# Packed products for two levels, sample rows turned in column groups, and other row-block chunks at the start

## The edit

- Levels 5 and 6: the decayed rows of the later halves are written side by side, and those of the earlier halves too, so that each head takes one 128x128 product for the two of before. The diagonal blocks of that product are copied out by plain copies (8 for level 5, 4 for level 6), where masked copies of whole banks stood. Two masks fewer are made.
- Sample rows of i, v and of the first three batches of the first block's output: four transposes of 8 columns, one behind the other in 8 partitions of the bank, become four products with the identity, each into its own 32 partitions of the bank (four column groups), at 128 columns. Four copies of 8x128 take them out, where one of 8x512 stood.
- Chunks at the start: seven (2, 2, 2, 2, 2, 3, 3 row blocks) for six (2, 2, 2, 2, 4, 4). The seventh takes its semaphores from a later use.
- Two products of constants before the wait for the logits, and two behind the counts of the routing chain.

```diff
 WARM_UP = 15
-CUTS = (0, 2, 4, 6, 8, 12, 16)
+CUTS = (0, 2, 4, 6, 8, 10, 13, 16)
 CHUNKS = len(CUTS) - 1
...
             return buf[:, :, 0:NP_].rearrange("p k (b w x) -> p k b w x", w=2, x=h)[:, :, :, side, :]
+        def packed(h, side):
+
+            if h < 32:
+                return halves(z, h, side)
+            return z[:, :, P * side:P * side + P].rearrange("p k (b x) -> p k b x", x=h)
+
         def total(buf, h, side):
...
         psum = [ctx.enter_context(nc.psum_tensor(f"bank{b}", [P, 512], F32)) for b in range(8)]
-        x_in = [sem(f"x_in{q}") for q in range(CHUNKS)]; side_in = sem("side_in"); par_in = sem("par_in"); ws_ready = sem("ws_ready"); ln1_in = sem("ln1_in"); router_in = sem("router_in")
+        x_in = [sem(f"x_in{q}") for q in range(CHUNKS - 1)]; side_in = sem("side_in"); par_in = sem("par_in"); ws_ready = sem("ws_ready"); ln1_in = sem("ln1_in"); router_in = sem("router_in")
         landed = [sem(f"landed{s}") for s in range(8)]
         w_used = sem("w_used"); once_in = {7: sem("once_in7"), 9: sem("once_in9")}
-        first_in = [sem(f"first_in{c}") for c in range(CHUNKS)]; first_hi = sem("first_hi"); first_lo = sem("first_lo")
+        x_in.append(once_in[7])
+        first_in = [sem(f"first_in{c}") for c in range(CHUNKS - 1)] + [once_in[9]]; first_hi = sem("first_hi"); first_lo = sem("first_lo")
         raw_in = [sem(f"raw_in{s}") for s in range(4)]; hi_ready = sem("hi_ready"); lo_ready = sem("lo_ready")
...
                                pattern=[[-1, P]], channel_multiplier=1)
-            for lv in range(7):
+            for lv in range(5):
                 h = 1 << lv
...
                     pe.wait_ge(evacuated, 3)
-                for tt in range(3):
-                    m = P if tt < 2 else NS
+                for tt in range(2):
                     for j in range(4):
-                        mm = pe.transpose(psum[4 + tt][0:m, P * j:P * (j + 1)], src[:, 4 * batch + j, P * tt:P * tt + m], ident[:, :])
+                        mm = pe.transpose(psum[4 + tt][:, P * j:P * (j + 1)], src[:, 4 * batch + j, P * tt:P * tt + P], ident[:, :])
                     mm.then_inc(done, 1)
+                for j in range(4):
+                    mm = pe.matmul(psum[6][32 * j:32 * j + NS, 0:P], src[:, 4 * batch + j, 2 * P:2 * P + NS], ident[:, :], start=True, stop=True)
+                mm.then_inc(done, 1)
             def level(lv):
...
                     pe.wait_ge(lvl_z, lv + 1)
-                if lv == 7:
+                if lv >= 5:
                     for h in range(H):
                         if h % 4 == 0:
-                            pe.wait_ge(lvl_cp, 4 * 7 + h // 4 + 1)
+                            pe.wait_ge(lvl_cp, 4 * lv + 2 * (h // 4) + (1 if lv == 5 else 2))
                         mm = pe.matmul(psum[4 + h // 4][:, P * (h % 4):P * (h % 4 + 1)], z[:, h, 0:P], z[:, h, P:2 * P], start=True, stop=True)
                         if h % 4 == 3:
-                            mm.then_inc(lvl_mm, 1)
+                            mm.then_inc(lvl_mm, 1 if lv == 7 else 2)
                     return
...
                 pe.wait_ge(lvl_cp, 4 * (3 if batch == 0 else 4))
-                for tt in range(3):
-                    m = P if tt < 2 else NS
+                for tt in range(2):
                     for j in range(4):
-                        mm = pe.transpose(psum[4 + tt][0:m, P * j:P * (j + 1)], vi[:, 4 * batch + j, P * tt:P * tt + m], ident[:, :])
+                        mm = pe.transpose(psum[4 + tt][:, P * j:P * (j + 1)], vi[:, 4 * batch + j, P * tt:P * tt + P], ident[:, :])
                     mm.then_inc(v_tr, 1)
+                for j in range(4):
+                    mm = pe.matmul(psum[6][32 * j:32 * j + NS, 0:P], vi[:, 4 * batch + j, 2 * P:2 * P + NS], ident[:, :], start=True, stop=True)
+                mm.then_inc(v_tr, 1)
             def side(n):
...
                     for j in js:
-                        mm = pe.transpose(psum[4 + tt][0:m, P * j:P * (j + 1)], xt[:, 4 * batch + j, P * tt:P * tt + m], ident[:, :])
+                        if tt == 2 and batch < 3:
+                            mm = pe.matmul(psum[6][32 * j:32 * j + NS, 0:P], xt[:, 4 * batch + j, 2 * P:2 * P + NS], ident[:, :], start=True, stop=True)
+                        else:
+                            mm = pe.transpose(psum[4 + tt][0:m, P * j:P * (j + 1)], xt[:, 4 * batch + j, P * tt:P * tt + m], ident[:, :])
                     if done:
...
             raw_logits(3).then_inc(raw_mm, 1)
+            def fill(times):
+
+                for _ in range(times):
+                    pe.matmul(psum[1][:, 0:P], ones[:, :], ones[:, :], start=True, stop=True)
+
+            fill(2)
             pe.wait_ge(raw_ev, 1)
...
             mm.then_inc(lg_mm, 1)
-            for _ in range(KEEP_WARM):
-                pe.matmul(psum[1][:, 0:P], ones[:, :], ones[:, :], start=True, stop=True)
+            fill(KEEP_WARM)
             pe.wait_ge(sel_ready, 1)
...
             mm.then_inc(count_mm, 1)
+            fill(2)
             def gather_part(p, r):
...
                 if first and m in once:
-                    pe.wait_ge(once_in[m], 16)
+                    pe.wait_ge(once_in[m], 32)
                     return once[m]
...
                 h = 1 << lv
-                act.activation(halves(z, h, 1), halves(pcum, h, 1), ACT.Exp).then_inc(lvl_exp, 1)
-                act.activation(halves(z, h, 0), halves(scum, h, 0), ACT.Exp).then_inc(lvl_exp, 1)
+                act.activation(packed(h, 1), halves(pcum, h, 1), ACT.Exp).then_inc(lvl_exp, 1)
+                act.activation(packed(h, 0), halves(scum, h, 0), ACT.Exp).then_inc(lvl_exp, 1)
             func = {"q": ACT.Silu, "i": ACT.Copy, "v": ACT.Gelu_apprx_tanh, "u": ACT.Gelu_apprx_tanh, "g": ACT.Silu,
...
             def evac_tm(tr, ev, dst, batch):
-                for tt in range(3):
-                    m = P if tt < 2 else NS
+                for tt in range(2):
                     dve.wait_ge(tr, 3 * batch + tt + 1)
-                    dve.tensor_copy(dst[0:m, tt, 512 * batch:512 * batch + 512], psum[4 + tt][0:m, :]).then_inc(ev, 1)
+                    dve.tensor_copy(dst[:, tt, 512 * batch:512 * batch + 512], psum[4 + tt][:, :]).then_inc(ev, 1)
+                dve.wait_ge(tr, 3 * batch + 3)
+                for j in range(4):
+                    at_col = 512 * batch + P * j
+                    ins = dve.tensor_copy(dst[0:NS, 2, at_col:at_col + P], psum[6][32 * j:32 * j + NS, 0:P])
+                ins.then_inc(ev, 1)
             def copies(lv):
...
                         dve.tensor_copy(scx[:, 4 * r:4 * r + 4, :], psum[4 + r][:, :].rearrange("p (h t) -> p h t", t=P)).then_inc(lvl_cp, 1)
+                    return
+                if lv >= 5:
+                    x = 1 << lv
+                    for r in range(2):
+                        dve.wait_ge(lvl_mm, 4 * (lv + 1) + 2 * r + 2)
+                        for n in range(P // x):
+                            tt, first = divmod(2 * x * n, P)
+                            ins = dve.tensor_copy(sc[first:first + x, 4 * r:4 * r + 4, tt, first + x:first + 2 * x],
+                                                  psum[4 + r][x * n:x * n + x, :].rearrange("p (h t) -> p h t", t=P)[:, :, x * n:x * n + x])
+                        ins.then_inc(lvl_cp, 2)
+                    dve.wait_ge(lvl_cp, 4 * (lv + 2))
                     return
...
                 dve.wait_ge(lvl_exp, 2 * lv + 2)
-                dve.tensor_tensor(halves(z, h, 1), halves(z, h, 1), halves(qf, h, 1), ALU.mult)
-                dve.tensor_tensor(halves(z, h, 0), halves(z, h, 0), halves(kf, h, 0), ALU.mult).then_inc(lvl_z, 1)
+                dve.tensor_tensor(packed(h, 1), packed(h, 1), halves(qf, h, 1), ALU.mult)
+                dve.tensor_tensor(packed(h, 0), packed(h, 0), halves(kf, h, 0), ALU.mult).then_inc(lvl_z, 1)
                 lo_to(n + 4)
...
             def h_tm(batch):
-                for tt in range(3):
-                    m = P if tt < 2 else NS
+                for tt in range(2):
                     dve.wait_ge(h_tr, 3 * batch + tt + 1)
-                    dve.bn_stats(stat[0:m, tt, batch, :], psum[4 + tt][0:m, :])
-                    dve.tensor_copy(in_four(x1[0:m, tt, 512 * batch:512 * batch + 512]), by_four(psum[4 + tt][0:m, :])).then_inc(h_ev, 1)
+                    dve.bn_stats(stat[:, tt, batch, :], psum[4 + tt][:, :])
+                    dve.tensor_copy(in_four(x1[:, tt, 512 * batch:512 * batch + 512]), by_four(psum[4 + tt][:, :])).then_inc(h_ev, 1)
+                dve.wait_ge(h_tr, 3 * batch + 3)
+                rows = x1[0:NS, 2, 512 * batch:512 * batch + 512]
+                for j in range(4):
+                    ins = dve.tensor_copy(in_four(rows)[:, :, 32 * j:32 * j + 32], by_four(psum[6][32 * j:32 * j + NS, 0:P]))
+                ins.then_inc(h_ev, 1)
+                dve.wait_ge(h_ev, 3 * batch + 3)
+                dve.bn_stats(stat[0:NS, 2, batch, :], rows)
```

## The program it belongs to

```python
proj = jnp.einsum('btd,dc->btc', x, w_in)
u_pre, v_pre, q_pre, f_pre, i_pre, g_pre, gate_a, gate_b = jnp.split(proj, _split_points(), axis=-1)
y_a, v_rows = chunk_spatial_gating(u_pre, v_pre, sgu_ln_g, sgu_ln_b, w_s, b_s)
y_b, S_new = hgrn2_mix(q_pre, f_pre, i_pre, g_pre, lb, hgrn_norm_g, S0)
merged = jax.nn.sigmoid(gate_a) * (y_a @ w_out_a) + jax.nn.sigmoid(gate_b) * (y_b @ w_out_b)
x = layer_norm(ALPHA * x + merged @ w_o, ln1_g, ln1_b)
x = layer_norm(ALPHA * x + moe_ffn(x, router_w, router_b, w_gate, w_up, w_down), ln2_g, ln2_b)
```

## The kernel as it stood

| | |
|---|---|
| time, median of 3 runs | 1685.97 us (1684.93 to 1686.99) |
| the profiled execution: own time, span | 1685.67 us, 1683.9 us |
| PE, matmul | busy 1591.5 us, 95% |
| DVE, VectorE | busy 687.7 us, 41% |
| ACT, ScalarE | busy 387.9 us, 23% |
| DMA | 545.86 MB, mean 324 GB/s; 427 to 429 GB/s in nearly all slices of the expert stage |
| granted TensorE clock | 0.994 of full speed over the span |
| the chain that ended last | PE 76%, DMA 21%, DVE 2% |

### Its profile

The page is one execution under the profiler, slowest core; times in us unless marked ns, Lnnn a source line. Parts: engine busy times, 40 slices in busy tenths (PEclk is TensorE's granted clock), DMA queues, the critical chain, the costliest instruction groups (busy, mean ns, idle before and its releaser), DMA issues.

```text
span 1683.9 us, 23728 instructions
## 1 busy us (share of the span) xinstructions
PE 1591.5 (95%) x10368; PEld 1070.2 (64%) x10368; DVE 687.7 (41%) x999; ACT 387.9 (23%) x406; POOL 42.8 (3%) x79
## 2 busy tenths in 40 slices
PE   8999999999999999999999988998898899889985
PEld 8999999999999999983533523434234224225322
DVE  6546678648585575555511110121021111104506
ACT  6553555523454332330000000000000000000000
POOL 2000000012000000000000000000000000000000
PEclk9999999999999999999999999999999999999997
DMA  9676465579656759979999999999999999999995
GB/s 259 188 210 169 133 193 154 151 210 328 194 158 179 238 180 307 280 291 385 429 427 428 428 428 429 429 429 429 428 428 429 429 429 428 428 429 428 428 414 210
DMA packets 252783, 545.86 MB, mean 324 GB/s; under 512 B 6144, under 2 KB 219216, under 8 KB 228384
## 3 DMA queue, kind: packets, MB, share of 16 engines
q1 hardware_dynamic: 245920, 527.06, 82.9%
q0 software_dynamic: 4640, 15.47, 2.8%
q10 hardware_dynamic: 2144, 2.16, 0.4%
HBM read 537.73 MB, written 6.95 MB: 323 GB/s over the span
## 4 chain that ended last, share of the span: by engine, by line
PE 76%; DMA 21%; DVE 2%; issue 0%; ACT 0%; ACTq 0%; DVEq 0%; POOL 0%
PE bank L612 12%; PE bank L965 12%; PE bank L613 12%; PE bank L614 12%; DMA ring_high<-wu 11%; PE bank L897 11%; DMA ring_low<-wu 9%; PE bank L871 5%; PE bank L1019 3%; PE bank L655 2%; PE bank L983 1%; DMA reg_uv<-x_t 1%; DMA reg_uv<-state 0%; PE bank L1013 0%; PE bank L914 0%; PE bank L1004 0%
## 5 line engine op out<-in xcount | busy, mean ns | idle before, releaser
L612 PE MATMUL bank<-x_hi,w_hi 128*128 128x264 f32 x1200 | 343.4, 286 | 1.0 <-DVE w_lo L1242 1.0
L614 PE MATMUL bank<-x_hi,w_lo 128*128 128x264 f32 x1216 | 344.3, 283 | 0.0
L613 PE MATMUL bank<-x_lo,w_hi 128*128 128x264 f32 x1200 | 340.0, 283 | 0.0
L1242 DVE TENSOR_TENSOR w_lo<-ring_low,w_hi 128x2048 fp32r<-128x2048 f32 x107 | 244.8, 2288 | 149.9 <-ACT w_hi L1072 149.5
L897 PE MATMUL bank<-ring_low,reg_pk 128*64 128x512 f32 x1008 | 225.4, 595 | 34.4 <-DMA ring_low<-wu 28.5
L897 PE MATMUL bank<-ring_high,reg_pk 128*64 128x512 f32 x1024 | 228.3, 595 | 26.1 <-DMA ring_high<-wu 26.1
L1072 ACT CAST w_hi<-ring_low 128x2048 fp32r<-128x2048 f32 x107 | 203.6, 1903 | 140.1 <-PE bank L614 86.8
L614 PEld LDWEIGHTS bank<-x_hi,w_lo 128*128 128x128 f32 x1216 | 228.0, 187 | 0.0
L612 PEld LDWEIGHTS bank<-x_hi,w_hi 128*128 128x128 f32 x1200 | 226.1, 188 | 2.2 <-DVE w_lo L1242 1.2
L613 PEld LDWEIGHTS bank<-x_lo,w_hi 128*128 128x128 f32 x1200 | 226.3, 189 | 0.1
L897 PEld LDWEIGHTS bank<-ring_low,reg_pk 128*64 128x64 f32 x1008 | 69.5, 137 | 185.9 <-issue 125.6
(11 more groups left out here) (337 smaller groups left out, 1729.4 us busy)
## 6 DMA issues: line engine op xcount, KB each, us to landing
ring_low<-w_in SPq DMA_DIRECT2D x76, 1024.0 KB, 5.8
ring_high<-wg SPq DMA_DIRECT2D x34, 2048.0 KB, 35.3
ring_low<-wu SPq DMA_DIRECT2D x33, 2048.0 KB, 27.9
ring_high<-wd SPq DMA_DIRECT2D x32, 2048.0 KB, 33.1
ring_low<-wd SPq DMA_DIRECT2D x31, 2048.0 KB, 31.6
ring_low<-wg SPq DMA_DIRECT2D x30, 2048.0 KB, 35.3
ring_high<-wu SPq DMA_DIRECT2D x30, 2048.0 KB, 26.8
ring_low<-wo SPq DMA_DIRECT2D x16, 1024.0 KB, 6.8
```

The lines of the kernel that those rows point to most:

```text
L612: pe.matmul(out, hi[k], of_hi[:, k, :], start=(k == 0), stop=False)
L613: pe.matmul(out, hi[k], of_lo[:, k, :], start=False, stop=False)
L614: mm = pe.matmul(out, lo[k], of_hi[:, k, :], start=False, stop=(k == kk - 1))
L1242: dve.tensor_tensor(lo_of(q), raw_of(q), hi_of(q).bitcast(F32), ALU.subtract).then_inc(lo_ready, 1)
```

## A guess before measuring

TensorE was taken to bound the kernel ahead of the experts, the weight stream from 985 us on. Levels 3.6, turns 1.0 and start 0.6 sum to 5.2 us of 1685.97, so 1680.8 us, range 1678.6 to 1683.0.

## Timing with the edit

Run time stayed within half a per cent, down by 0.14%.

The changed kernel takes 1684.01 us (median of 20 executions, 1681.73 to 1686.04), the kernel before beside it 1685.87 us (1684.38 to 1687.27). The ratio is 0.9986 with a 95% interval of 0.9980 to 0.9992: faster by 1.9 us, and by the interval between 1.3 and 3.4 us. Predicted were 5.2 us less and 1680.8 us; the median lies 1.0 us above the upper end of the range, 1683.0 us.

What follows compares the result with a forecast made beforehand.

Steps and rivals of the forecast that it cites:

- step 3: Sample-row turns of i, v and h: seven batches in four column groups save 0.15 us each, 1.0 us.
- TensorE bounds the stage ahead of the experts: Ahead of the experts: TensorE is busy throughout 60 to 340 us, so a product saved there moves everything behind it.
- the experts' stream begins and ends as much earlier: Expert weights: finished tiles release the stream's first transfers, so it should begin and end as much earlier as TensorE.
- Two levels of 3.57 us become two of 1.78 us, 3.6 us: Levels 5 and 6: packed to eight products each, as level 7 is, they save 2 x 1.79 = 3.6 us.
- Three blocks for four bring the start forward by 0.6 us: Start: last x chunk's landing stays, cast and split behind it shorten by about a quarter, first streamed tile 0.6 us earlier.
- The constant products cost nothing: Routing chain: the constant products fit into its waits, counted as 0.
- they bring nothing: Constant products: the granted clock is 0.994 over the span anyhow, so their gain was counted as 0.

## Afterwards

### Why the prediction was wrong

The direction was right, the size was not: 5.2 us were forecast, and 1.9 us were measured (1.3 to 3.4 by the interval). What carries the gain is what was meant to: **the two packed levels save 3.57 us of TensorE time in the trace, and with them alone the kernel took 1683.42 us against 1686.44 us.** What the rest of the change was to add, it didn't, and the products in column groups took part of the gain away. The traces differ by 2.7 us, 2.5 us less than the forecast: 1.7 us of that are the column groups, 0.4 us the start, and 0.4 us a routing chain that took longer, for which the forecast had nothing; two smaller terms cancel. With the transposes of the sample rows put back, and all else as changed, the kernel took 1682.07 us, ratio 0.9973 to the kernel before (0.9962 to 0.9985), a point estimate beyond that of the whole change (0.9986, 0.9980 to 0.9992). These intervals overlap; what the groups cost is read from the stretches of the traces, where they alone stand in or are taken out (step 3).

1. **TensorE bounds the stage ahead of the experts, and the experts' stream begins and ends as much earlier: near for the changed kernel, not so for every one.** In it a shift of 3.04 us at the first gather (the first products of the experts) became 2.7 us at the end of the span. With the transposes put back 4.58 us there became 3.2 us, and with the packed levels alone 3.95 us became 1.4 us. In the latter the gather took 1.6 us longer at a lower granted clock. In both TensorE then waited for a transfer of expert weights, 0.68 us at 923 us and 0.78 us at 926 us, where it waited for none before or with the whole change. With the transposes put back another 0.6 us went behind 985 us. What made those transfers later is open.

2. **Two levels of 3.57 us become two of 1.78 us, 3.6 us: right.** The stretch with both got 3.57 us shorter with the change, 3.58 us with the levels alone.

3. **Sample rows turned in column groups save 0.15 us a batch, 1.0 us in seven: wrong, they cost 0.67 us** (0.39 us in the batches of i and v, 0.28 us in those of h). In the kernel before with this part alone the same stretches got 0.41 and 0.27 us longer, and with the transposes put back they were as before. This is the term that was furthest off, by 1.7 us. Its sizes were near: four transposes at 0.44 us, the eight grouped instructions at 0.33 us where 0.29 us was estimated. What the sum left out stands behind them: the next tile's first product takes 0.32 us instead of 0.12 us, and its weight load begins only after 0.22 us without one. Per batch 0.33 + 0.20 - 0.44 = +0.09 us. Written one behind the other instead of in groups, the same products took 0.97 us, with the same 0.22 us behind them; so the groups work, and the idle time comes with the narrow products. The trace of before shows that cost already, behind the eight grouped products (128x32 weights) of a sample state, from whose 0.57 us the 0.29 us were estimated (start us, us, what):

```profile
379.78 0.57 PE bank L753 x8
380.35 0.32 PE bank L612
```

   The second line is the next wide product, with 0.32 us for its usual 0.12 us. The Trainium skill, TensorEngine Tiling (Array Packing), Key Properties, says that a change of the tiling mode drains TensorE. Idle weight loads of 0.17 us ahead and 0.22 us behind would fit that; but the products without groups show the same two, so these runs don't tie them to the groups.

4. **Three blocks for four bring the start forward by 0.6 us, with ScalarE's and VectorE's work on the first streamed tile as the limit: 0.23 us in the trace, and the limit was only half named.** That work did set the start, but it begins when the tile's own transfer lands. The chunks were done 1.2 us before that tile's split (VectorE taking out the low part), as this line of TensorE's (start us, us, line, shapes, wait before) shows:

```profile
27.51 0.39 PE L619 MATMUL bank<-x_hi,w_early 128*128 128x264 f32 x1 [1.21 <-DVE w_lo L1262]
```

   The split waited for the cast, and the cast for the tile's transfer, which landed at 23.2 us. The kernel before shows that wait already: ScalarE was idle for 0.76 us ahead of the same cast, for the same transfer. In one execution with that transfer moved ahead of two chunks, a chunk landed at 21.4 us and the streamed tile began at 30.8 us for 27.51 us. In the seven kernels that leave that transfer in its place, the streamed tile's first product came 4.28 to 4.36 us behind the start of this cast, and the cast began at 23.19, 23.21 and 23.45 us with the old chunks (23.45 in the kernel before), at 22.65 to 23.37 us with the new ones (23.22 in the changed kernel). So the landing sets the start with either, and the 0.23 us can't be told from its scatter.

5. **The constant products cost nothing: right; they bring nothing: not shown.** With the transposes put back and all constant products in place, the routing chain (from the last output tile's addition to the first gather) took 9.70 us, before 9.68 us. In the changed kernel it took 10.11 us, but the 0.43 us aren't due to the late constant products, the two behind the counts. VectorE's read of the ranks (each row's place in its expert, from TensorE) waited 0.54 us with the late ones and without them, and 0.19 us in the kernel with the transposes put back; the instruction behind that read took 0.65 us for 0.57 us. That they bring nothing was read from one execution of before, in which the clock held. Three other kernels without the late ones had a first gather of 7.25 us, at a granted clock down to 0.50; four with them had 5.59 to 5.62 us. As times, 1683.29 us without them and 1684.01 us with them, each against its own runs of before (0.9980 and 0.9986, intervals that overlap), don't show a gain from them.

The sum by the trace: -0.23 + 0.39 - 3.57 - 0.34 + 0.28 + 0.43 + 0.34 = -2.7 us, of 1683.9. Three of these terms the prediction didn't have: a wait of TensorE near the first sample state that came out shorter (-0.34), the routing chain (+0.43), and the experts (+0.34). The first and the last also differ between executions that no edit there tells apart: the kernel with the column groups alone lost 2.3 us near that state. The wait ahead of the ranks was 0.54 us in the three kernels that have the column groups together with the packed levels, and 0.19 us in the five others; these three share VectorE's instructions. Why that set of instructions waits longer stays open. The step from 2.7 us in the traces to 1.9 us in the medians lies within the scatter of single executions, which was 1681.73 to 1686.04 us for the changed kernel; what the scatter comes from isn't shown.

### What to carry to other kernels

Price an instruction that is put between others by what its neighbours take too: eight narrow products took 0.33 us, about the 0.29 us that was estimated, and the next wide product lost 0.20 us; the line behind the products that the estimate was read from showed that loss before the change. Before a chunk is split finer, look at which transfer the engine behind it waits for next; here the chunks were done 1.2 us ahead of that tile, and TensorE waited these 1.2 us. And a clock that held in one profiled execution isn't a clock that holds: look at what the engine did ahead of it, not only at the mean over the span.

### What the runs showed of the hardware

Two results were unexpected. Narrow products with the identity (128x8 weights) leave the weight-load engine idle for 0.17 us ahead and 0.22 us behind, while narrow transposes of the same tiles (four in a batch of 12 that takes 1.31 us) leave none; eight grouped products with 128x32 weights in the kernel before leave it idle for 0.41 us behind. And TensorE's granted clock fell from 1.00 to 0.50, that is from 2.4 to 1.2 GHz, in the first gather of three kernels, where TensorE had been busy for 0.57, 1.00 and 1.00 us of the 1.50 us ahead (the lowest readings were 0.50, 0.56 and 0.50); in the kernel before it had been busy for 0.99 us, and the clock stayed full. The Trainium skill, TensorE: Matmul & The Clock Gate, What's actually happening, lists the states 1.2 and 2.4 GHz, and calls the number of matmuls at the lower one run-variable. The traces agree, with 0.50 as the lowest reading, and with nearly the same activity followed by either clock. What decides between the two isn't shown.
